# Cached keys transposed by two DMA transposes instead of TensorE, with new instruction and load orders

## The diff under test

- The PE steps `kt` (8 TensorE transposes each) and the DVE steps `kt` (a copy of 128x1024 bf16 each) are gone. Two steps `kt` on the SP queue take their place, each one DMA transpose of 8 blocks from `ckb`, counted by a new semaphore `s_kt`.
- The transposed keys now lie in the buffer of the norm weights, so the DMA transposes wait until all 18 row blocks are normalised (`s_hn`). The samples' scratch moves from that buffer into `ckb`, so `zt` and `zk` wait for both transposes, as `ssc` does.
- The lists of PE, ACT, DVE, POOL and SP, the banks, and the order of the loads on the POOL queue (`LOADS`) are new throughout. On SP `sld` (the pool state of the samples, which waits for the sample rows to be normalised) now stands ahead of the load `ld.10`, the first row block of the third tile.

The lists of PE, ACT and DVE are cut to the places where `kt` stood:

```diff
--- before.py
+++ after.py
@@ -57,80 +57,80 @@
 
-LOADS = [('x', 4), ('w', 0), ('x', 5), ('x', 6), ('w', 3), ('x', 9), ('w', 4), ('x', 7), ('w', 2), ('w', 6),
-         ('w', 5), ('x', 8), ('w', 1), ('w', 8), ('c', 0), ('w', 7), ('wp', 0), ('wo', 0), ('wo', 1),
-         ('wo', 5), ('wo', 7), ('wo', 2), ('wo', 6), ('wo', 4), ('wo', 3)]
+LOADS = [('x', 4), ('w', 0), ('x', 5), ('x', 6), ('w', 3), ('x', 7), ('w', 4), ('w', 2), ('w', 5), ('w', 6),
+         ('x', 8), ('w', 1), ('w', 7), ('x', 9), ('c', 0), ('w', 8), ('wp', 0), ('wo', 2), ('wo', 7),
+         ('wo', 3), ('wo', 6), ('wo', 5), ('wo', 1), ('wo', 4), ('wo', 0)]
 
 ORDER = {
...
-        out1.0.3.1@1 nrm.1.7@3 z1.2.17@2 out.0.3.1 ga1.1.3@3 ga.1.3 kt.0@0 sc.1.0 z1.2.4@1 z.2.4 z1.1.14@3
-        z.1.14 sc.1.1 z1.2.16@0 z1.2.15@1 z.2.17 z.2.15 pv.1.0 z.2.16 pv.1.1 pp.1.0@3 kt.1@1 sc.1.2 z1.2.14@2
-        pp.2.1@0 z1.2.1@1 sc.1.3 z.2.14 pv.1.2 z.2.1 sc.1.4 ga1.2.0@3 ga.2.0 out1.1.0.1@0 out1.1.0.0@1 out.1.0.0
...
+        out1.0.3.1@1 nrm.1.7@3 z1.2.17@2 out.0.3.1 ga1.1.3@3 ga.1.3 sc.1.0 z1.2.4@1 z1.1.14@3 z.2.4 z.1.14
+        sc.1.1 z1.2.16@0 z1.2.15@1 z.2.17 pv.1.0 z.2.15 z.2.16 pv.1.1 sc.1.2 z1.2.14@2 z1.2.1@1 pp.2.1@0
+        pp.1.0@3 sc.1.3 z.2.1 pv.1.2 ga1.2.0@3 z.2.14 sc.1.4 out1.1.0.0@1 ga.2.0 out.1.0.0 out1.1.0.1@0 pv.1.3
...
-        out.0.3.0 nq.2.7 nq.1.7 pd.2.1 out.0.3.1 mk.1.0 kt.0 mk.1.1 eb.1.0 kt.1 pp.1.0 mk.1.2 pd.2.0 xh.16
-        pp.2.1 xh.17 mk.1.3 out.1.0.0 pd.2.2 mk.1.4 pp.2.0 mk.1.5 out.1.0.1 eb.1.1 pp.2.2 pd.2.3 pp.2.3 nq.3.0
...
+        nq.2.7 out.0.3.1 nq.1.7 pd.2.1 xh.15 mk.1.0 mk.1.1 eb.1.0 mk.1.2 pp.1.0 pd.2.0 xh.16 xh.17 pp.2.1 mk.1.3
+        out.1.0.0 pd.2.2 pp.2.0 eb.1.1 mk.1.4 out.1.0.1 pp.2.2 mk.1.5 pd.2.3 nq.3.0 pp.2.3 nq.2.0 mk.1.6 mk.1.7
...
 ENGINES = ("PE", "ACT", "DVE", "POOL", "SP")
 
-LOADS = [('x', 4), ('w', 0), ('x', 5), ('x', 6), ('w', 3), ('x', 9), ('w', 4), ('x', 7), ('w', 2), ('w', 6),
-         ('w', 5), ('x', 8), ('w', 1), ('w', 8), ('c', 0), ('w', 7), ('wp', 0), ('wo', 0), ('wo', 1),
-         ('wo', 5), ('wo', 7), ('wo', 2), ('wo', 6), ('wo', 4), ('wo', 3)]
+LOADS = [('x', 4), ('w', 0), ('x', 5), ('x', 6), ('w', 3), ('x', 7), ('w', 4), ('w', 2), ('w', 5), ('w', 6),
+         ('x', 8), ('w', 1), ('w', 7), ('x', 9), ('c', 0), ('w', 8), ('wp', 0), ('wo', 2), ('wo', 7),
+         ('wo', 3), ('wo', 6), ('wo', 5), ('wo', 1), ('wo', 4), ('wo', 0)]
 
 ORDER = {
     "PE": """
-        warm.1.5 warm.5.4 xt.0@0 warm.3.5 xt.1@1 warm.0.6 warm.6.5 xt.2@2 z1.0.1@3 xt.3@0 xt.4@1 z1.0.0@2
-        z1.h.0@0 z.h.0 z.0.0 z.0.1 nrm.0.0@1 nrm.h.0@3 z1.0.6@1 z.0.6 z1.0.7@3 nrm.0.6@2 z.0.7 xt.5@0 z1.0.8@2
-        nrm.0.7@0 z.0.8 z1.0.9@1 xt.6@0 nrm.0.8@3 z.0.9 z1.0.5@0 z1.0.4@3 z.0.4 z1.h.1@2 z.0.5 z.h.1 nrm.0.9@3
-        ga1.0.1@0 ga1.0.2@2 ga1.0.3@3 ga.0.2 ga1.0.0@1 ga.0.1 ga.0.0 z1.h.2@2 sc.0.0 z.h.2 z1.0.2@0 z1.0.3@1
-        ga.0.3 z.0.3 z.0.2 pv.0.0 sc.0.1 z1.0.14@3 z.0.14 z1.1.1@2 pv.0.1 z1.0.16@1 z.0.16 z1.0.17@3 z.0.17
-        xt.7@0 xt.8@1 pp.0.0@3 sc.0.2 z1.0.15@0 z.1.1 pp.0.1@1 tr.0.0@3 sc.0.3 z.0.15 z1.1.9@3 z.1.9 xt.9@2
-        pv.0.2 pp.0.2@0 z1.1.15@1 sc.0.4 nrm.1.9@0 z.1.15 z1.1.2@2 pv.0.3 ga1.1.0@0 z1.1.16@3 z.1.16 ga.1.0
-        hist.0@1 tr.0.1@3 sc.0.5 z1.1.5@0 pv.0.4 hist.1@3 z.1.5 z.1.2 z1.1.3@1 pp.0.3@3 pv.0.5 z.1.3 sc.0.6
-        out1.0.0.0@2 z1.1.4@3 z.1.4 tr.0.2@0 sc.0.7 out1.0.0.1@1 out.0.0.0 out.0.0.1 ga1.1.1@0 ga.1.1
-        out1.0.1.1@3 out1.0.1.0@2 pp.1.1@1 out.0.1.0 z1.1.17@0 ga1.1.2@1 pv.0.6 pv.0.7 ga.1.2 out1.0.2.1@2
-        z.1.17 pp.1.2@1 out.0.1.1 out1.0.2.0@0 out.0.2.0 tr.0.3@1 out.0.2.1 z1.2.6@3 z.2.6 z1.2.3@1 pp.1.3@0
-        z.2.3 z1.1.8@2 nrm.2.6@0 z1.1.0@1 z.1.0 z.1.8 nrm.1.0@0 z1.2.2@3 z.2.2 z1.2.8@0 nrm.1.8@1 z.2.8 z1.2.5@3
+        warm.5.4 warm.1.5 xt.0@0 warm.3.5 xt.1@1 warm.0.6 warm.6.5 xt.2@2 z1.0.1@3 xt.3@0 z1.0.0@2 xt.4@1 z.0.0
+        z1.h.0@0 z.h.0 nrm.0.0@1 z.0.1 nrm.h.0@3 z1.0.6@1 z.0.6 z1.0.7@3 nrm.0.6@2 xt.5@0 z.0.7 z1.0.8@2
+        nrm.0.7@0 z.0.8 xt.6@0 z1.0.9@1 nrm.0.8@3 z.0.9 z1.0.5@0 z1.0.4@3 z.0.4 z.0.5 z1.h.1@2 nrm.0.9@3 z.h.1
+        ga1.0.1@0 ga.0.1 ga1.0.2@2 ga.0.2 ga1.0.0@1 ga.0.0 ga1.0.3@3 sc.0.0 z1.0.2@0 z1.0.3@1 ga.0.3 z.0.3
+        z1.h.2@2 z.h.2 sc.0.1 z.0.2 pv.0.0 z1.0.14@3 z1.1.1@2 z.0.14 z1.0.16@1 pv.0.1 z.0.16 z1.0.17@3 z.0.17
+        xt.7@0 xt.8@1 pp.0.0@3 sc.0.2 z1.0.15@0 tr.0.0@3 z.1.1 sc.0.3 z.0.15 pv.0.2 pp.0.1@1 z1.1.9@3 z.1.9
+        pp.0.2@0 xt.9@2 z1.1.15@1 sc.0.4 nrm.1.9@0 z.1.15 z1.1.2@2 pv.0.3 ga1.1.0@0 z1.1.16@3 z.1.16 ga.1.0
+        hist.0@1 sc.0.5 tr.0.1@3 z1.1.5@0 hist.1@3 z1.1.3@1 pv.0.4 z.1.5 pp.0.3@3 z.1.2 pv.0.5 z.1.3 sc.0.6
+        out1.0.0.0@2 out.0.0.0 z1.1.4@3 tr.0.2@0 sc.0.7 z.1.4 out1.0.0.1@1 out.0.0.1 ga1.1.1@0 ga.1.1 pv.0.6
+        out1.0.1.0@2 z1.1.17@0 pp.1.1@1 out.0.1.0 pv.0.7 ga1.1.2@1 z.1.17 ga.1.2 out1.0.1.1@3 out1.0.2.1@2
+        pp.1.2@1 out.0.1.1 out1.0.2.0@0 tr.0.3@1 out.0.2.0 out.0.2.1 z1.2.6@3 z1.2.3@1 z.2.6 pp.1.3@0 z.2.3
+        z1.1.8@2 nrm.2.6@0 z1.1.0@1 z.1.0 z.1.8 nrm.1.0@0 z1.2.2@3 z.2.2 z1.2.8@0 nrm.1.8@1 z.2.8 z1.2.5@3
         z1.1.6@1 nrm.2.8@2 z.2.5 z.1.6 z1.2.7@2 nrm.1.6@0 z.2.7 out1.0.3.0@3 z1.1.7@0 nrm.2.7@1 out.0.3.0 z.1.7
-        out1.0.3.1@1 nrm.1.7@3 z1.2.17@2 out.0.3.1 ga1.1.3@3 ga.1.3 kt.0@0 sc.1.0 z1.2.4@1 z.2.4 z1.1.14@3
-        z.1.14 sc.1.1 z1.2.16@0 z1.2.15@1 z.2.17 z.2.15 pv.1.0 z.2.16 pv.1.1 pp.1.0@3 kt.1@1 sc.1.2 z1.2.14@2
-        pp.2.1@0 z1.2.1@1 sc.1.3 z.2.14 pv.1.2 z.2.1 sc.1.4 ga1.2.0@3 ga.2.0 out1.1.0.1@0 out1.1.0.0@1 out.1.0.0
-        pp.2.0@3 sc.1.5 pv.1.3 out.1.0.1 z1.3.1@1 pp.2.2@2 z1.3.0@3 z.3.0 z.3.1 sc.1.6 nrm.3.0@0 pv.1.4 z1.2.0@2
-        z.2.0 z1.3.4@1 pv.1.5 pp.2.3@0 sc.1.7 z.3.4 z1.3.16@0 z.3.16 z1.3.17@3 z.3.17 z1.3.3@1 z.3.3 nrm.2.0@0
-        z1.3.9@3 z.3.9 z1.3.6@0 nrm.3.9@1 z1.3.14@2 z.3.6 z.3.14 nrm.3.6@1 zt.s@3 z1.3.7@1 zk.s@0 z1.3.2@3 z.3.2
-        ga1.2.1@2 ga.2.1 tt.s@0 tk.s@3 pv.1.6 z.3.7 nrm.s.0@2 ga1.2.2@2 pv.1.7 snk@0 nrm.3.7@3 ga.2.2 z1.3.8@0
-        ga1.2.3@3 ga.2.3 z.3.8 pps@2 ssc@1 out1.1.1.0@3 z1.2.9@2 nrm.3.8@1 out.1.1.0 z.2.9 z1.3.5@1 nrm.2.9@3
-        z.3.5 z1.3.15@0 spv@31 sc.2.0 z.3.15 out1.1.1.1@2 sc.2.1 fin_u@1 out.1.1.1 out.s.0.1@3 pv.2.0 pv.2.1
-        sc.2.2 out1.1.2.0@0 out.1.2.0 out1.1.3.0@2 sc.2.3 out1.1.2.1@3 pv.2.2 out.1.2.1 pv.2.3 sc.2.4 ga1.3.0@0
-        out1.1.3.1@3 sc.2.5 ga.3.0 out.1.3.0 out.1.3.1 pv.2.4 sc.2.6 out1.2.0.0@1 out.2.0.0 pv.2.5 sc.2.7
-        out1.2.0.1@2 out1.2.1.1@3 out.2.0.1 sc.3.0 pp.3.1@0 out1.2.1.0@1 pv.2.6 out.2.1.0 pv.2.7 pp.3.3@2
-        out.2.1.1 pp.3.2@0 sc.3.1 out1.2.2.0@1 out.2.2.0 pv.3.0 sc.3.2 out1.2.2.1@3 pp.3.0@2 out.2.2.1 sc.3.3
-        pv.3.1 ga1.3.1@1 out1.2.3.0@0 out.2.3.0 sc.3.4 pv.3.2 out1.2.3.1@2 out.2.3.1 pv.3.3 sc.3.5 ga.3.1
-        ga1.3.2@3 ga.3.2 sc.3.6 tr.3.0@0 pv.3.4 ga1.3.3@2 out1.3.0.0@1 tr.3.1@3 pv.3.5 out.3.0.0 ga.3.3 sc.3.7
-        out1.3.0.1@0 out.3.0.1 tr.3.2@1 pv.3.6 pv.3.7 out1.3.1.0@3 out.3.1.0 out1.3.2.0@1 out1.3.1.1@2 tr.3.3@0
-        out.3.1.1 out1.3.2.1@3 out.3.2.0 out.3.2.1 out1.3.3.1@2 out1.3.3.0@0 out.3.3.0 out.3.3.1
+        out1.0.3.1@1 nrm.1.7@3 z1.2.17@2 out.0.3.1 ga1.1.3@3 ga.1.3 sc.1.0 z1.2.4@1 z1.1.14@3 z.2.4 z.1.14
+        sc.1.1 z1.2.16@0 z1.2.15@1 z.2.17 pv.1.0 z.2.15 z.2.16 pv.1.1 sc.1.2 z1.2.14@2 z1.2.1@1 pp.2.1@0
+        pp.1.0@3 sc.1.3 z.2.1 pv.1.2 ga1.2.0@3 z.2.14 sc.1.4 out1.1.0.0@1 ga.2.0 out.1.0.0 out1.1.0.1@0 pv.1.3
+        pp.2.0@3 out.1.0.1 z1.3.1@1 sc.1.5 pp.2.2@2 z1.3.0@3 z.3.0 z.3.1 sc.1.6 pv.1.4 nrm.3.0@0 z1.2.0@2
+        z1.3.4@1 z.3.4 sc.1.7 pp.2.3@0 pv.1.5 z.2.0 z1.3.16@0 z.3.16 z1.3.17@3 z.3.17 nrm.2.0@0 z1.3.3@1
+        z1.3.9@3 z.3.9 z.3.3 z1.3.6@0 nrm.3.9@1 z.3.6 z1.3.14@2 z.3.14 nrm.3.6@1 zt.s@3 z1.3.7@1 zk.s@0 z1.3.2@3
+        z.3.2 ga1.2.1@2 tk.s@3 ga.2.1 tt.s@0 pv.1.6 z.3.7 nrm.s.0@2 ga1.2.2@2 pv.1.7 snk@0 nrm.3.7@3 ga.2.2
+        z1.3.8@0 ga1.2.3@3 ga.2.3 pps@2 z.3.8 ssc@1 out1.1.1.0@3 z1.2.9@2 nrm.3.8@1 out.1.1.0 z.2.9 z1.3.5@1
+        nrm.2.9@3 z.3.5 z1.3.15@0 spv@31 sc.2.0 out1.1.1.1@2 z.3.15 sc.2.1 out.1.1.1 fin_u@1 out.s.0.1@3 sc.2.2
+        pv.2.0 out1.1.2.0@0 pv.2.1 out.1.2.0 out1.1.3.0@2 sc.2.3 out1.1.2.1@3 out.1.2.1 pv.2.2 sc.2.4 pv.2.3
+        out1.1.3.1@3 ga1.3.0@0 sc.2.5 ga.3.0 out.1.3.0 pv.2.4 sc.2.6 out.1.3.1 out1.2.0.0@1 pv.2.5 out.2.0.0
+        sc.2.7 out1.2.0.1@2 out.2.0.1 pv.2.6 sc.3.0 out1.2.1.0@1 pv.2.7 pp.3.1@0 out.2.1.0 pp.3.3@2 out1.2.1.1@3
+        out.2.1.1 sc.3.1 out1.2.2.0@1 out.2.2.0 sc.3.2 pv.3.0 pp.3.2@0 out1.2.2.1@3 pp.3.0@2 out.2.2.1 pv.3.1
+        ga1.3.1@1 sc.3.3 out1.2.3.0@0 out.2.3.0 sc.3.4 pv.3.2 out1.2.3.1@2 out.2.3.1 pv.3.3 sc.3.5 ga1.3.2@3
+        ga.3.2 tr.3.0@0 ga.3.1 ga1.3.3@2 pv.3.4 sc.3.6 ga.3.3 out1.3.0.0@1 sc.3.7 pv.3.5 tr.3.1@3 out.3.0.0
+        out1.3.0.1@0 out.3.0.1 out1.3.1.1@2 pv.3.6 pv.3.7 tr.3.2@1 out1.3.1.0@3 out.3.1.0 out.3.1.1 out1.3.2.0@1
+        out.3.2.0 out1.3.2.1@3 tr.3.3@0 out.3.2.1 out1.3.3.0@0 out.3.3.0 out1.3.3.1@2 out.3.3.1
     """,
     "ACT": """
```

(90 more changed lines are left out.)

## The program it belongs to

```python
h = rms(x) * norm_w                      # 1024 wide
z = h @ w_in                             # q | k | v | gate_attn | u | gate_pool, 2304 columns
q, k = rms(q) * q_norm_w, rms(k) * k_norm_w
# prompt: window attention over the last 128 positions, with a sink per head, in blocks of 128
# sample: attention over cache_k / cache_v (128 cached positions) plus the new position
s = einsum('bqkgd,bskd->bkgqs', q, concat(cache_k, k)) * 64 ** -0.5
o = einsum('bkgqs,bskd->bqkgd', softmax_with_sink(s), concat(cache_v, v))
pool = group_linear(trailing_mean(u, 2 / 4 / 8 / 16) - u) * pool_scale
y = x + concat(o * silu(gate_attn), pool * silu(gate_pool)) @ w_out
# further outputs: the last window of keys, values and u of the prompt, and those of each sample
```

## Baseline

| | us |
|---|---|
| median of 3 runs | 263.07 |
| lowest and highest | 262.82, 263.16 |
| the profiled execution | 262.9 |
| its span, slowest core / fastest core | 261.4 / 259.3 |
| PE (TensorE matmul) busy | 244.2 (93%) |
| ACT busy | 176.5 (68%) |
| DVE busy | 147.4 (56%) |
| POOL busy | 87.6 (34%) |

### Its profile

The page is one execution under the profiler, slowest core; times in us unless marked ns, Lnnn a source line. Parts: engine busy times, 40 slices in busy tenths (PEclk is TensorE's granted clock), DMA queues, the critical chain, the costliest instruction groups (busy, mean ns, idle before and its releaser), DMA issues.

```text
span 261.4 us, 5090 instructions; the slowest of 8 cores (259.3 to 261.4 us)
## 1 busy us (share of the span) xinstructions
PE 244.2 (93%) x1637; PEld 118.0 (45%) x1637; DVE 147.4 (56%) x250; ACT 176.5 (68%) x270; POOL 87.6 (34%) x94
## 2 busy tenths in 40 slices
PE   5878899999899999999999999998999999999994
PEld 1356344555354444433445464444444444444541
DVE  1564432158677785344516886150747886896752
ACT  4636678887897885776799968875776664438500
POOL 3069000047540779400101774131146132211110
PEclk9997999999999999999999999999999999999998
DMA  6999999995694569896042343961070176864046
GB/s 179 264 249 208 178 208 186 170 198 93 165 284 148 125 142 239 234 275 159 0 40 58 66 112 31 181 203 12 3 130 3 20 227 192 197 181 163 4 180 235
DMA packets 23787, 38.82 MB, mean 149 GB/s; under 512 B 14288, under 2 KB 14960, under 8 KB 23617
## 3 DMA queue, kind: packets, MB, share of 16 engines
q1 hardware_dynamic: 19919, 27.50, 39.4%
q0 software_dynamic: 3696, 10.91, 23.3%
q10 hardware_dynamic: 146, 0.08, 0.3%
HBM read 34.67 MB, written 11.21 MB: 176 GB/s over the span
## 4 chain that ended last, share of the span: by engine, by line
PE 73%; ACT 11%; issue 7%; DVE 4%; DMA 3%; POOL 1%; ACTq 0%; SPq 0%; DVEq 0%; POOLq 0%
PE BB L536 29%; PE BB L686 17%; PE BB L595 10%; PE BS L630 3%; DMA xb<-xh 3%; PE BO L650 3%; PE BB L605 2%; ACT L756 2%; ACT hn L778 2%; PE BB L527 1%; ACT PT L865 1%; PE BB L532 1%; DVE hn L894 1%; DVE PT L979 1%; PE BB L612 1%
## 5 line engine op out<-in xcount | busy, mean ns | idle before, releaser
L536 PE MATMUL BB<-hT,win 128*128 128x512 bf16 x408 | 96.1, 379 | 0.5 <-ACT lnb L855 0.4
L686 PE MATMUL BB<-wout,mixT 128*128 128x512 bf16 x256 | 61.4, 379 | 0.2 <-DVE mixT L958 0.2
L536 PEld LDWEIGHTS BB<-hT,win 128*128 128x128 bf16 x408 | 38.0, 97 | 45.5 <-issue 5.2
L865 ACT ACTIVATE PT<-BS 128x1024 bf16<-128x1024 f32 x32 | 32.7, 1023 | 25.0 <-PE BS L630 16.8
L756 ACT ACT_TABLE_LOAD x36 | 46.2, 1283 | 2.6 <-PEq L235 2.0
L1136 POOL TENSOR_TENSOR mixt<-og,sga 128x512 bf16<-128x512 f32 x16 | 23.0, 1436 | 64.5 <-DVE og L994 58.7
L1118 POOL TENSOR_TENSOR pta<-uT 128x527 f32<-128x527 f32 x16 | 18.2, 1135 | 78.4 <-ACT uT L827 47.4
L979 DVE TENSOR_TENSOR PT<-PT,cstf 128x1024 bf16<-128x1024 bf16 x32 | 26.5, 832 | 20.9 <-ACT PT L865 20.7
L686 PEld LDWEIGHTS BB<-wout,mixT 128*128 128x128 bf16 x256 | 23.8, 98 | 27.4 <-issue 2.5
L595 PE MATMUL BB<-win,hT 128*128 128x512 bf16 x128 | 30.7, 379 | 1.5 <-ACT lnb L855 1.1
L929 DVE SCALAR_TENSOR_TENSOR qTn<-BB,cstf,lnb 128x512 bf16<-128x512 f32 x16 | 12.0, 750 | 25.0 <-ACT lnb L858 24.9
(11 more groups left out here) (139 smaller groups left out, 255.4 us busy)
## 6 DMA issues: line engine op xcount, KB each, us to landing
xb<-xh SPq DMA_DIRECT2D x12, 512.0 KB, 7.0
yb<-xh SPq DMA_DIRECT2D x12, 512.0 KB, 8.4
y<-yb SPq DMA_DIRECT2D x12, 512.0 KB, 4.3
win<-w_in POOLq DMA_DIRECT2D x9, 512.0 KB, 16.6
xb<-xh POOLq DMA_DIRECT2D x4, 512.0 KB, 10.3
wout<-w_out POOLq DMA_DIRECT2D x8, 256.0 KB, 35.0
y<-xb SPq DMA_DIRECT2D x3, 512.0 KB, 2.9
nvs<-cv SPq DMA_DIRECT2D x3, 256.0 KB, 11.1
```

The lines of the kernel that those rows point to most:

```text
L536: ins = h.matmul(bank[:, 0:T], win[:, j, k, :], H[:, k, 0:T], start=(k == 0), stop=(k == 7))
L686: ins = h.matmul(bank[:], mixT[src % 2][:, m, b * 128:(b + 1) * 128], wout[:, m, nh * 512:(nh + 1) * 512], start=(m == 0), stop=(m == 7))
L865: h.activation(out=PT[(n - 1) % NPT][:].rearrange("p h q -> p (h q)"), in_=scores(step[1], step[2]), func=AF.Exp, scale=0.125).then_inc(s_ ...
```

## On the chip

Slower: a run takes 1.4% more time than it did.

The changed kernel took 266.97 us (median of 6 runs, 265.97 to 267.75) against 263.12 us before (median of 6, 262.82 to 263.57): 1.45% slower, ratio 1.0145, 95% interval 1.012 to 1.0169.

The account below looks back on a forecast made before the run. The prediction took TensorE to bound the kernel where the change acts. Removed transposes, one run whole and half the other, gave about 0.9 us: 263.07 - 0.9, so about 262.1 us, range 260.2 to 264.2 us.

Parts of the forecast that it names:

- the new orders move many small waits both ways: Reordered engine lists throughout the kernel: counted as nothing in the middle, and as most of the width of the range.
- The strongest case for slower: Third tile's first row block, loaded 17 us later behind the pool-state load: ScalarE waits about 2 us, TensorE behind, 264.2 us.
- the removed transposes should give back 0.9 us: Two TensorE runs of eight transposes, 0.61 us each: the first counted whole, half of the second, about 0.9 us saved.
- 7.98 of 8 us busy: TensorE's busy time just ahead of the removed steps, read as TensorE bounding the kernel there.
- half off only for the second step: Second removed transpose run began after a 0.52 us wait for ScalarE, so half of its 0.61 us was counted.
- the VectorE copies lay off the path: Two removed copies, 1.4 us together, with VectorE busy 2.52 of 4 us there: may save a wait or two.
- the two DMA transposes of the keys had room: Issued once the last row block is normalised, due before the sample projections: room expected for both.

Follow-up runs that it names:

- the named part alone: Kernel before with only the cached keys' TensorE transposes and VectorE copies replaced by two DMA transposes, buffers swapped, other orders as before: 265.40 us, ratio 1.0057.

## Looking back

### Why the prediction was wrong

The forecast was 262.1 us, about 1 us faster (its own terms, 263.07 less 0.915, give 262.2); 266.97 us was measured, 3.85 us slower.

**Main cause: three copies from DRAM to DRAM, moved into the busiest stretch of the SP queue.** The copies of the old cache rows and of the pool state (0.95 MB) came to stand among the output stores, the residual loads and the transposes of the third tile. Put into the kernel before without anything else of the change, this stretch of the list made it 1.82% slower (interval 1.45 to 2.2%); the same stretch with the three copies left early made no difference (ratio 0.9996, 0.9972 to 1.0019). Taken out of the changed kernel's stretch, the copies brought it from a ratio of 1.0145 to 1.0037, about 2.8 of the 3.85 us, if ratios from two measurements are set against each other. The first transpose behind them, which TensorE needs for the output projection, landed after 7.9 us instead of 2.4. In that trace TensorE waited for it by 2.0 to 2.3 us on three of the eight cores and by 0 to 0.5 us on the others. ScalarE computes 32 exponentials, one for each step of scores, and they serve as marks of time. From the 23rd to the 32nd, a stretch with the wait in it, those three needed 32.6 to 34.0 us and the others 30.4 to 31.0. They ended at 264.0 to 264.3 us; the slowest core is the metric.

The Trainium skill, "DMA: Bandwidth & Descriptors", section "Queues, rings and completion order", says that descriptors of one queue are consumed in ring order on each DMA engine. The traces agree: on one queue the same transpose landed in 2.4 to 2.7 us with nothing heavy ahead of it, in 3.6 to 5.6 us behind stores and loads, and in 6.2 to 8.6 us behind the copies too.

**On one of the three cores the clock adds to it.** There TensorE had 3.01 busy us of 5, and its granted clock was then 0.86 and 0.80 of full in the two stretches of 5 us; four matmuls took 1.90 us instead of 1.04. The stretch from the 23rd to the 32nd exponential was 3.7 us longer there than on a core that did not wait, of which 2.0 us is the wait itself. The other two, with waits of 2.1 and 2.3 us, kept a granted clock of 1.00 and needed 2.2 and 2.5 us more. So the wait costs without the clock as well. The ends of the cores hold other losses too. One of the three had a granted clock of 0.66 from 25 to 30 us, was then nearly 2 us behind the quick cores, and waited for the transpose as well; the fourth late core, with such a dip and a wait of only 0.5 us, ended at 263.7 us. Another of the three had needed 84.3 us from its first to its ninth exponential, 1.7 us more than the quickest cores; the waits there are told at the end of this part.

**The step that failed outright: "the new orders move many small waits both ways; I give them nothing in the middle".** The prediction treated the reordering as noise and looked at one moved load. That one, the first row block of the third tile going out at 65.89 instead of 48.99 us, was harmless: ScalarE began the block at 77.60 us without a wait. The strongest case for slower, ScalarE waiting about 2 us for its rows and TensorE behind it, was thus named in the right queue and at the wrong place. Four blocks later such a wait did come: the load of that block went out some 8 us later than before, ScalarE waited 3.0 to 4.9 us for it, and TensorE 1.2 us behind it on one core and 0.4 us or less on the others. The larger loss lay among the copies, which the prediction does not mention. To find the right one, one had to list which bulk transfers change sides with a transfer that TensorE waits for, and compare with the landing before (2.4 us) and the time to its first use.

**The step that was mis-sized: the removed transposes should give back 0.9 us.** They gave nothing. With the named part alone the kernel took 265.4 us, 0.57% more than before (0.33 to 0.81%). TensorE did lose 1.2 us of work, but around it ScalarE is full with exponentials, gates and table loads of 1.28 us. Behind the first removed step the exponential follows such a table load at once, and it started 82.0 to 82.1 us after the first exponential of the kernel on all cores before, and on six of eight cores without the transposes (82.7 and 82.8 on two). Around the second the exponentials followed each other after 5.22 and 2.68 us before, and after 5.23 and 2.68 us without the transposes; TensorE's wait of 0.73 us ahead of the second removed step turned into one of 0.96 us ahead of the scores. The prediction read "7.98 of 8 us busy" as TensorE being the bound, and took half off only for the second step. But a TensorE that is busy because it works ahead of ScalarE is not the bound. The Trainium skill, "Perfetto Trace Analysis", section "Identifying the Most-Contended Engine", says that the busy share of matmuls is not a good measure of how close TensorE is to its roofline. In this case the share did not tell what less work would be worth either: 7.98 of 8 us busy ahead of the removed steps, and nothing gained by removing them.

**What was right:** the VectorE copies lay off the path, and the two DMA transposes of the keys had room; they went out at 148.9 and 150.8 us, over 20 us ahead of the sample projections.

**What stays open.** With the copies early the changed kernel is still 0.37% behind, and with the whole stretch as before, on another chip, 0.87%; the intervals overlap. In the latter two cores also lost 1.0 us of TensorE behind a late residual load. The named part alone measured 0.57%. Of that, the traces show 0.3 us on every core, ahead of the third tile's first exponential, with TensorE's wait for the sample queries grown from 0.49 to 0.84 us. Most of the rest lies, in the one trace of it, ahead of the first exponential (at 48.0 to 51.4 us, against 47.7 to 49.6), where its lists are those of before; so how much of the 0.57% is the price of the named part is open. The new orders show their cost in the traces before the third tile's first exponential: from the first to the ninth the cores needed 82.6 to 84.3 us instead of 82.0 to 82.1, and from there to the 17th mostly 67.6 us instead of 67.0, of which 0.3 us is that of the named part. With the copies early, the time from there to the end was 62.3 to 62.7 us, against 62.2 to 63.2 before. Three new waits of TensorE come with the new orders: 1.2 us near 106 us on one core and 0.4 us or less on the others, behind the ScalarE wait for a row load told above; 1.01 us for a pooling result ahead of an output projection near 147 us, and 0.88 us for a gate on ScalarE ahead of the samples' pooling matmul near 187 us. None was undone alone, so their price is read from a trace and not measured.

### What to carry to other kernels

Before moving a bulk copy in an in-order issue queue, look at what the next transfers behind it feed: a copy that nobody waits for belongs where the DMA engines are idle, here between 192 and 203 us (a DMA share of 0.00 to 0.02), not among loads that wait for stores. Moving the one late transfer ahead is not the cure; with the copies left behind it the next transfer stalled, and the kernel took 274.4 us. Work taken off an engine that is busy without a gap may be worth nothing. Look first whether the consumer of its results waits for it: compare the distances of one repeated instruction of the consumer.

### What the runs showed of the hardware

- A small transpose (128x512 bf16) landed in 2.4 to 2.7 us alone, in 3.6 to 5.6 us behind output stores and residual loads of 16 to 512 KB on the same queue, and in 6.2 to 8.6 us with three DRAM copies of 248 to 448 KB added to these. Among the copies a 16 KB store took 7.2 us on the slowest core, against 4.1 us before.
- The same instruction lists made some cores of one execution wait 2 us and others not at all, and which cores ended late changed from run to run (0, 2, 5 and 7 in one, 0 and 3 in another).
- A wait of 7.0 us of TensorE was followed at once by a group of four matmuls at 1.87 us; at full clock such a group takes 1.03 us. After a wait of 2.0 us the first group still took 1.06 us and one 1.3 us later 1.90 us, while after waits of 2.1 and 2.3 us on two other cores all groups kept 1.02 to 1.04 us.
